# Softmax normalisation moved from the probabilities to the gates, in a latent attention of 8 heads

**Trace summary.** One profiled execution on the slowest core, in us unless ns is written; L12 is line 12 of the kernel. 1 busy time (PEld: TensorE's weight loads), 2 busy tenths in 40 slices (PEclk: granted clock), 3 DMA queues, 4 the chain that ended last, 5 costly groups with the idle time before them and its releaser, 6 DMA issues. The chain is left out here.

```text
span 2951.1 us, 30727 instructions
## 1 busy us (share of the span) xinstructions
PE 2662.7 (90%) x11185; PEld 1833.4 (62%) x11185; DVE 1943.6 (66%) x3165; ACT 917.9 (31%) x1649; POOL 833.7 (28%) x619
## 2 busy tenths in 40 slices
PE   5999789968599978799999999999999997999967
PEld 1444345457356556577787899987788884444456
DVE  6677369998676578665841777774764425887553
ACT  2121131101344332446434555554432220111132
POOL 0000000023021156676632222116632221233235
PEclk9999899989799989899999999999999998999988
DMA  5122300110100044245746221305321123111043
GB/s 166 61 79 82 130 23 29 36 37 1 57 1 1 1 178 150 67 140 182 274 157 218 79 79 40 86 15 164 122 79 43 44 78 153 47 61 61 29 178 107
DMA packets 101231, 260.78 MB, mean 88 GB/s; under 512 B 9939, under 2 KB 29083, under 8 KB 96480
## 3 DMA queue, kind: packets, MB, share of 16 engines
q1 hardware_dynamic: 101088, 258.90, 26.0%
HBM read 197.91 MB, written 60.96 MB: 88 GB/s over the span
## 5 line engine op out<-in xcount | busy, mean ns | idle before, releaser
L313 PE MATMUL psum<-part,part 128*128 128x512 f32 (+1 forms) x1984 | 765.2, 386 | 60.5 <-POOL part L1688 28.3
L314 PE MATMUL psum<-part,part 128*128 128x512 f32 (+1 forms) x1984 | 743.5, 375 | 0.0
L315 PE MATMUL psum<-part,part 128*128 128x512 f32 (+1 forms) x1984 | 741.3, 374 | 0.0
L1688 POOL TENSOR_TENSOR part<-arena,part 128x512 fp32r<-128x512 f32 (+1 forms) x298 | 428.9, 1449 | 679.3 <-ACT part L1682 678.8
L313 PEld LDWEIGHTS psum<-part,part 128*128 128x128 f32 x1984 | 378.9, 191 | 148.6 <-POOL part L1688 50.2
L314 PEld LDWEIGHTS psum<-part,part 128*128 128x128 f32 x1984 | 379.7, 191 | 70.1 <-issue 2.7
L315 PEld LDWEIGHTS psum<-part,part 128*128 128x128 f32 x1984 | 378.6, 191 | 71.8
L1682 ACT ACTIVATE part<-arena 128x512 fp32r<-128x512 f32 (+1 forms) x298 | 181.7, 620 | 346.8 <-PE psum L315 231.0
L221 PE MATMUL psum<-arena 128*128 128x512 f32 (+1 forms) x672 | 232.8, 506 | 18.0 <-DMA arena<-in_w_f 9.9
L1219 POOL TENSOR_TENSOR arena<-arena 128x256 f32<-128x256 f32 x56 | 39.4, 705 | 666.5 <-PE psum L1232 666.5
L221 PEld LDWEIGHTS psum<-arena 128*128 128x128 f32 x672 | 114.5, 193 | 137.0 <-issue 128.1
(11 more groups left out here) (325 smaller groups left out, 4148.7 us busy)
## 6 DMA issues: line engine op xcount, KB each, us to landing
arena<-in_ada_w SPq DMA_DIRECT2D x24, 1024.0 KB, 6.1
arena<-in_w_hy SPq DMA_DIRECT2D x40, 512.0 KB, 3.3
scratch_spec<-arena SPq DMA_DIRECT2D x68, 256.0 KB, 2.0
arena<-scratch_spec SPq DMA_DIRECT2D x12, 1024.0 KB, 5.2
arena<-in_w_gate SPq DMA_DIRECT2D x16, 512.0 KB, 4.2
arena<-in_w_out SPq DMA_DIRECT2D x16, 512.0 KB, 3.9
arena<-in_w_mgate SPq DMA_DIRECT2D x16, 512.0 KB, 3.5
arena<-in_w_mout SPq DMA_DIRECT2D x16, 512.0 KB, 3.9
```

Of the source, the lines that this page charges most:

```text
L313: nc.tensor.matmul(acc, a_hi, b_hi, start=start, stop=False)
L314: nc.tensor.matmul(acc, a_hi, b_lo, start=False, stop=False)
L315: return nc.tensor.matmul(acc, a_lo, b_hi, start=False, stop=stop)
L1688: self.K.nc.gpsimd.tensor_tensor(self.lo[s][:, c], self.raw[s][:, c], self.hi[s][:, c].bitcast(F32), ALU.subtract).then_inc(self.split, 1)
```

**Timings so far.**

| what | value |
|---|---|
| time, median of 3 | 2954.92 us (2952.93 to 2957.9) |
| the profiled execution's own time | 2952.93 us |
| its span | 2951.1 us |
| TensorE matmul busy | 2662.7 us (90%) |
| VectorE, ScalarE, GpSimd busy | 1943.6 (66%), 917.9 (31%), 833.7 us (28%) |
| 1610 to 1990 us (the attention stage): TensorE busy | 372.45 of 380 us, granted clock 1.00 |
| same stretch: VectorE, ScalarE, GpSimd busy | 280.04, 211.72, 86.89 us |

**Computes.**

```python
# q: 128 latent and 64 rope columns, scale = 192 ** -0.5
s = (q_nope @ k_nope.T + q_rope @ k_rope.T) * scale
p = softmax(s, axis=-1)            # 1024 x 1280
o = (p @ v) * silu(gate)           # 1024 x 128
y = concat_heads(o) @ w_out        # the stage behind
```

**Change tried.** The 1280 probabilities stay unnormalised: the transposes now follow the exponentials directly. VectorE inverts the sums of a whole head (8 columns) at once. The inverses go to DRAM, transposed, and come back as a row of 1024 spread over 128 partitions; GpSimd multiplies the gate by it. ScalarE empties bank 7 into a raw tile, and GpSimd multiplies each head's raw 128x1024 tile by the scaled gate. The loads of the first two weight tiles of the stage behind move from the end of this stage to the start of that one.

```diff
...
 
 
 
-    def __init__(self, K, tag, tiles, free, raw, hi, lo, early=0):
-        self.K, self.tiles, self.free, self.early = K, tiles, free, early
+    def __init__(self, K, tag, tiles, free, raw, hi, lo):
+        self.K, self.tiles, self.free = K, tiles, free
         self.raw = [K.view(at, D) for at in raw]
         self.hi, self.lo = ([K.split_view(at, D) for at in ats] for ats in (hi, lo))
         self.loaded = [K.sem(f"{tag}_weights_loaded{s}") for s in range(2)]
...
         return slice(h * n, (h + 1) * n)
 
     def load(self, sp, i):
-        if self.early <= i < len(self.tiles):
+        if i < len(self.tiles):
             if i >= 2:
                 sp.wait_ge(self.split, 2 * (i - 1))
             source, n = self.tiles[i]
...
     def round(self, act, i, h):
         if i < len(self.tiles):
             c = self.columns(i, h)
-            if h == 0 and i >= self.early:
-                act.wait_ge(self.loaded[i % 2], 16 * (i // 2 + 1 - len(range(i % 2, self.early, 2))))
+            if h == 0:
+                act.wait_ge(self.loaded[i % 2], 16 * (i // 2 + 1))
             if i >= 2:
                 act.wait_ge(*self.free[i - 2][h])
             self.K.nc.scalar.activation(self.hi[i % 2][:, c], self.raw[i % 2][:, c], ACT.Copy).then_inc(self.rounded, 1)
...
     work = 16384
     q_hi, q_lo, r_st = ([K.split_view(work + 8192 * s + L * n, L) for s in (1, 0)] for n in range(3))
     k_hi, k_lo, w_hi, w_lo = ([K.split_view(work + 8192 * s + 3072 + LC * n, LC) for s in (1, 0)] for n in range(4))
+    raw = [K.view(32768 + L * n, L) for n in range(2)]
     out = K.view(35280, 8 * L).rearrange("p (m n) -> p m n", m=8)
     q_in, r_in, k_in, w_in = K.view(43472, L), K.view(44496, L), K.view(45520, LC), K.view(46800, LC)
     gate = [K.view(48080 + L * n, L) for n in range(2)]
+    inv_rows = K.view(50128, L)
     sums, inv, neg, top = K.view(51152, NU), K.view(51216, NU), K.view(51280, 2), K.view(51288, 2)
 
     S = lambda n: K.sem(f"mla_{n}")
...
     rounded, split = S("head_rounded"), S("head_split")
     scored, topped, maxed, exped = S("scored"), S("topped"), S("maxed"), S("exponentials")
     turned, hi_out, lo_out = S("transposed"), S("transposes_rounded"), S("transposes_split")
-    summed, gated, inverted, scaled = S("values_summed"), S("outputs_gated"), S("sums_inverted"), S("probabilities_scaled")
-    gate_in = [S(f"gates_loaded{n}") for n in range(2)]
-    early_in = S("next_weights_loaded")
+    summed, taken, inverted = S("values_summed"), S("sums_taken"), S("sums_inverted")
+    inv_out, inv_in, gate_in, gate_scaled, gated = (S(n) for n in ("inverses_out", "inverses_in", "gates_loaded",
+                                                                  "gates_scaled", "outputs_gated"))
     CH = [(0, 4), (4, 4), (8, 2)]
     SPANS = [[(0, 0, 512), (512, 512, 512), (1024, 1024, 256)], [(1536, 256, 512), (2048, 768, 512), (1280, 0, 256)]]
 
...
             if h + 1 < MLA_H:
                 load_head(h + 1)
             if h >= 2:
-                sp.wait_ge(gated, 4 * (h - 1))
-            sp.dma_start(gate[h % 2], dram["gate"][:, h, :]).then_inc(gate_in[h % 2], 16)
-        sp.wait_ge(split, 4 * MLA_H)
-        for n in range(2):
-            sp.dma_start([q_in, r_in][n], dram["w_mout"][n, :, :]).then_inc(early_in, 16)
-        sp.wait_ge(early_in, 32)
+                sp.wait_ge(gated, h - 1)
+            sp.dma_start(gate[h % 2], dram["gate"][:, h, :]).then_inc(gate_in, 16)
+            sp.wait_ge(inverted, h + 1)
+            sp.dma_start(dram["mla_inv"][h, :, :].rearrange("u p -> p u"), inv[:, 8 * h:8 * h + 8],
+                         allow_slow_non_contiguous=True).then_inc(inv_out, 16)
+            sp.wait_ge(inv_out, 16 * (h + 1))
+            if h:
+                sp.wait_ge(gate_scaled, h)
+            sp.dma_start(inv_rows, bass.AP(dram["mla_inv"].tensor, h * L, [[0, P], [1, L]])).then_inc(inv_in, 16)
 
     def tensor(pe):
         def score(u):
...
                 if g % 4 == 0:
                     pe.wait_ge(split, 4 * (g // 4) + 4)
                 if g:
-                    pe.wait_ge(gated, g)
+                    pe.wait_ge(taken, g)
             acc = K.bank(7, 256)
             for k in range(5 * part, 5 * part + 5):
                 c = slice(k * P, (k + 1) * P)
...
                 score(i)
             u = i - 1
             if 0 <= u < NU:
-                pe.wait_ge(scaled, u + 1)
+                pe.wait_ge(exped, u + 1)
                 turn(u, 0)
                 turn(u, 1)
             if i >= 3 and (i - 3) // 2 < NU // 2:
...
 
     def vector(dve):
         v = nc.vector
-        for i in range(NU + 3):
+        for i in range(NU + 1):
             if i < NU:
                 dve.wait_ge(scored, i + 1)
                 at = LC * (i % 2)
...
                 v.tensor_scalar(neg[:, i % 2:i % 2 + 1], top[:, i % 2:i % 2 + 1], -scale, None, ALU.mult)\
                     .then_inc(maxed, 1)
             u = i - 1
-            if 0 <= u < NU:
+            if u >= 0:
                 g = u // 2
                 for c, (k0, cnt) in enumerate(CH):
                     n = 3 * u + c
...
                     v.tensor_tensor(pT_lo[g % 2][:, k0:k0 + cnt, cols],
                                     chunk_bank(n, cnt).rearrange("p (k n) -> p k n", n=P),
                                     pT_hi[g % 2][:, k0:k0 + cnt, cols].bitcast(F32), ALU.subtract).then_inc(lo_out, 1)
-            if i < NU:
-                dve.wait_ge(exped, i + 1)
-                v.reciprocal(inv[:, i:i + 1], sums[:, i:i + 1]).then_inc(inverted, 1)
-                dve.wait_ge(inverted, i + 1)
-                v.tensor_scalar(probs[i % 2], probs[i % 2], inv[:, i:i + 1], None, ALU.mult).then_inc(scaled, 1)
-            if i >= 4 and i % 2 == 0:
-                g = (i - 4) // 2
-                h, c = g // 4, slice(256 * (g % 4), 256 * (g % 4) + 256)
-                dve.wait_ge(summed, g + 1)
-                dve.wait_ge(gate_in[h % 2], 16 * (h // 2 + 1))
-                v.tensor_tensor(out[:, h, c], K.bank(7, 256), gate[h % 2][:, c], ALU.mult).then_inc(gated, 1)
+                if u % 8 == 7:
+                    h = u // 8
+                    v.reciprocal(inv[:, 8 * h:8 * h + 8], sums[:, 8 * h:8 * h + 8]).then_inc(inverted, 1)
 
     a = nc.scalar.activation
 
...
             a(pT_hi[g % 2][:, k0:k0 + cnt, cols], chunk_bank(n, cnt).rearrange("p (k n) -> p k n", n=P), ACT.Copy)\
                 .then_inc(hi_out, 1)
 
-        for i in range(NU + 1):
+        for i in range(NU + 5):
             u = i - 1
             if 0 <= u < NU:
                 round_chunk(u, 0)
...
                   accum_out=sums[:, i:i + 1]).then_inc(exped, 1)
             if 0 <= u < NU:
                 round_chunk(u, 2)
+            if i >= 4 and i % 2 == 0 and (i - 4) // 2 < NU // 2:
+                g = (i - 4) // 2
+                h = g // 4
+                act.wait_ge(summed, g + 1)
+                if h >= 2 and g % 4 == 0:
+                    act.wait_ge(gated, h - 1)
+                a(raw[h % 2][:, 256 * (g % 4):256 * (g % 4) + 256], K.bank(7, 256), ACT.Copy)\
+                    .then_inc(taken, 1)
             if i == 1:
                 round_part(act, 0, 3)
             if i < NU and i // 8 + 1 < MLA_H and 3 < i % 8:
...
         for h in range(MLA_H):
             if h + 1 < MLA_H:
                 split_head(h + 1)
+            g = gate[h % 2]
+            pool.wait_ge(gate_in, 16 * (h + 1))
+            pool.wait_ge(inv_in, 16 * (h + 1))
+            p.tensor_tensor(g, g, inv_rows, ALU.mult).then_inc(gate_scaled, 1)
+            pool.wait_ge(gate_scaled, h + 1)
+            pool.wait_ge(taken, 4 * (h + 1))
+            p.tensor_tensor(out[:, h, :], raw[h % 2], g, ALU.mult).then_inc(gated, 1)
 
     return Programs(sync=sync, tensor=tensor, vector=vector, scalar=scalar, gpsimd=gpsimd, load_scores=load_scores,
                            round_keys=round_keys, round_part=round_part)
...
     S = K.sem
     products, middles = S("chain_products"), S("chain_middles")
     W = WeightStream(K, "chain", weight, [[(middles, n), (products, n)] for n in users], (43472, 44496), (45520, 46544),
-                     (47568, 48592), early=2)
+                     (47568, 48592))
     N = HalfNorm(K, "norm3", lambda k, j: xT[:, k, span(j)], 8, D, (6, 7),
                  (51688, 52200, 29184, 30208), (33792, 34304), 28160)
     o_rounded, o_split = S("mla_outputs_rounded"), S("mla_outputs_split")
```

**Effect.** The edit cost 0.61% of the run time.

The changed kernel takes 2971.7 us (median of 5, 2970.11 to 2976.82) against 2954.92 us before (2952.93 to 2958.21 in the same 5 rounds): a ratio of 1.0061, 95% interval 1.0044 to 1.0078, so 16.8 us slower. That is 0.7 us above the predicted range, and the loss is 16.8 us where 9.6 were forecast. The profiled execution has a span of 2970.2 us.

What follows compares the result with a forecast made beforehand. TensorE was taken to bound the attention stage, so only its end counts: about +4.7 us to the last gated output, then 3.9 us for late weights and another microsecond of low clock, +9.6 us: 2964.5 us, between 2959.5 and 2971.

Steps and rivals of the forecast that it cites:

- the write of the inverses at 1.8 us: After the last head's last split, the write of its inverses to DRAM takes at least 1.8 us, uncovered.
- The scalings on VectorE lie beside the path: Attention stage, steady part: taking 64 scalings of 887 ns from VectorE gives nothing, since TensorE bounds the stage.
- The last unit gains 2.7 us: Stage end: last transposes start about 1.7 us earlier; avoiding the low clock may give about another 1 us.
- Spread read 3.9 us, two multiplications 5.3 us, issues and waits 1 us: Last head, after the write: 512 KB read about 3.9 us, GpSimd multiplications 2 x 2.66 us, issues and waits about 1 us.
- The late weights cost 3.9 us and a cold TensorE another: Stage behind: first weight tile is rounded 3.9 us later; TensorE, idle longer, may start at low clock for another microsecond.
- The rival that TensorE's steady part was held up by VectorE: Steady part: relieving VectorE's chain gives 0.3 us a unit, 19 us over 64, about 2946 us; chance of faster 0.04.

**Why the prediction was right in its direction and too small in size.**

**The main cause.** The kernel became 16.8 us slower because the inverses of the last head now make a round trip through DRAM that nothing covers, between the last unit and the barrier, and because the next stage's first weights are loaded only behind that barrier. By the traces, counted from the last unit, the next stage's first bank is emptied 17.7 us later: 12.8 us from the last head's output and 4.8 us from the late weights (the rest is rounding). With the last head's division left out (its write, its read and the scaling of its gate) and the weights loaded early, the kernel took 2953.23 us, 0.9988 of the kernel before (0.9977 to 1.0000).

**The step that failed: the write of the inverses at 1.8 us.** The prediction priced it by another small write of this kernel, 16 KB in 128 contiguous runs of 128 bytes that landed after 1.8 us. It took 11.7 us, 9.9 more, and that is more than the whole miss. What was overlooked stands in the diff: the write is transposed, so the 8 columns of 128 partitions go out as 1024 pieces of 4 bytes. With the same 4 KB in 128 runs of 32 bytes the last write took 3.2 us, and the kernel 2964.0 us instead of 2971.7. With the 1024 pieces kept but laid 512 bytes apart it took 4.0 us. So their count matters little; what is slow is 4-byte pieces side by side in DRAM. That they come from different partitions may be part of it, for the spaced pieces follow one another from the same partition; no run separates the two. The transfers themselves are short. From 1985.9 to 1997.8 us the DMA view of the changed kernel, in 40 slices of 0.3 us, shows:

```profile
DMA  0006630100000000000000000000000000000000
...
DMA packets 1041, 0.02 MB, mean 2 GB/s; under 512 B 1040, under 2 KB 1040, under 8 KB 1040
```

All packets are gone by about 1988.3 us, and SyncE, which waits for their landing, goes on at 1997.70: for some 9 us the view shows no packet at all. The packets themselves are no slower than the spaced ones: they keep 16 engines busy for 4.1% of these 11.9 us, the spaced pieces for 11.7% of 4.2 us, which is 0.49 us in both. The page "DMA: Bandwidth & Descriptors" of the Trainium skill (Anatomy of one DMA — SWDGE (gpsimd) path) says of another issuing path that most of a small transfer's fixed time is the receipt of its last write, heaviest where the target is HBM. The trace agrees that the time lies behind the packets. By that page of the Trainium skill the fixed time is about 2 us, an estimate by which the write would have been about as long as the prediction had it; 11.7 us were measured, and the measurement decides. The page "DMA: Bandwidth & Descriptors" of the Trainium skill (Specifications) says that under 512 B the engines do a read-modify-write. All three layouts are under 512 B and took 11.7, 4.0 and 3.2 us, so the size alone doesn't explain the wait. Neighbours that have to wait for each other would fit; no run here shows the mechanism itself.

**"The scalings on VectorE lie beside the path": right.** They were 56.8 us of VectorE's work, and taking them away left the distance from the first to the last unit's maximum at 363.5 us against 363.2. TensorE was busy for 355 of 358 us there in both. The new copies on ScalarE, the multiplications on GpSimd and seven slow writes of 9.1 to 11.3 us cost nothing either, for each had a head's time of 46 us to hide in.

**"The last unit gains 2.7 us": right, 3.0 us.** The last transposes waited 0.41 us for the exponentials instead of 2.14 us for the scaling. Behind the 2.14 us of idle time the granted clock had been 0.58 for 4 us, which is the 1.2 GHz level for most of it; behind 0.41 us it stayed at 1.00 (2.4 GHz), as was guessed:

```profile
1985.60:1989.60 4.00, 4.00 (x22) 0.58 0.00 0
```

```profile
1981.60:1984.60 3.00, 2.92 (x24) 1.00 0.00 0
```

The first of the two is the kernel before, the second the changed one.

**"Spread read 3.9 us, two multiplications 5.3 us, issues and waits 1 us": right in kind.** They took 3.9, 4.8 and about 0.1 us. The multiplications were priced by GpSimd's split of a 128x1024 tile, 2.66 us before; the same split takes 2.42 us in the changed kernel, and each of the two multiplications took 2.34 us. No run shows why.

**"The late weights cost 3.9 us and a cold TensorE another": the sum was right, the second half for a reason that was at best part of it.** With the weights loaded early again, the time from the next stage's start to its first emptied bank fell from 16.4 to 11.6 us, by 4.8. ScalarE's first wait is 3.4 us of it. The other 1.4 us begin with a second wait, of 1.0 us, that the prediction didn't have: ScalarE rounds the second weight tile before the other slices of the operand, and TensorE's second slice starts 1.2 us later by it. A longer idle time alone cost nothing: with the weights early TensorE had been idle for 20 us and emptied its first bank as soon as after the 4.6 us of the kernel before. But behind that second gap the clock stayed at the lower level for longer, with a granted clock of 0.63 in the first ten microseconds against 0.74 with the weights early and 0.84 before, and two runs with the same late weights and 0.60 and 0.55 there took 0.2 and 0.7 us longer to the first emptied bank. So the low clock is a part of the 1.4 us; how large a part, no run separates.

**The sum, mended.** 9.6 us as forecast, plus 9.9 for the write, less 0.5 for GpSimd, less 0.9 for the issues and less 0.3 for the last unit, give 17.8; the traces show 17.7 and the medians 16.8. The rival that TensorE's steady part was held up by VectorE fell: it would have moved the distance between first and last unit by 19 us, and it moved by 0.3.

**What to carry to other kernels.**

Work that moves off a busy engine gives nothing where that engine doesn't hold the path, and a longer way to the result, harmless while it overlaps the next tile, is paid in full once, at the last tile before a barrier: price the last one by itself. Read a DMA's price from its access pattern and not from its bytes: before taking a landing time from another transfer, see that its runs are as long. And look at what stands in the programs behind a late load, since it delays everything that an in-order engine has queued after it.

**What the hardware showed that was not expected.**

- A write of 4 KB to DRAM as 1024 pieces of 4 bytes, with neighbours in DRAM coming from different partitions, took 9.1 to 11.7 us from its issue to the next one; the same number of pieces 512 bytes apart took 3.0 to 4.0 us, and 128 runs of 32 bytes 1.4 to 3.3 us.
- The packets of the slow write were over about 2.3 us behind the issue, so the busy share of the DMA engines (0 in most of the wait) says nothing of it. It shows only as the wait of the instruction that needs the data.
- After 20 us without a matmul TensorE came back at the lower level (granted 0.50), as it did after 4.6 us, and kept it for some 5.1 us instead of 3.3 (one execution each). The first bank was emptied 11.6 us after the stage's start in both cases, as VectorE's splits held it up; where they didn't, with the weights late, the lower level lasted 7.5 to 8.9 us and the bank came the later the longer it lasted.
